# A weight ring of eight slots instead of ten, and H kept in SBUF through the expert stage

**Profiler page.** The page is one execution under the profiler, slowest core; times in us unless marked ns, Lnnn a source line. Parts: engine busy times, 40 slices in busy tenths (PEclk is TensorE's granted clock), DMA queues, the critical chain, the costliest instruction groups (busy, mean ns, idle before and its releaser), DMA issues. The chain is left out here.

```text
span 2607.6 us, 33904 instructions
## 1 busy us (share of the span) xinstructions
PE 2311.7 (89%) x13631; PEld 1314.0 (50%) x13631; DVE 827.6 (32%) x1648; ACT 496.3 (19%) x910; POOL 312.5 (12%) x267
## 2 busy tenths in 40 slices
PE   6999978889959999999956999969976999999976
PEld 4787535545445445545424666634544445545532
DVE  5642135553241111111143555552233111111106
ACT  2222123431100000000022444430110010000002
POOL 5252000001101101111011000001100111111102
PEclk9999987899959999999978999989987999999987
DMA  4100010010269999999765111101018999999947
GB/s 143 35 33 2 15 67 1 1 37 33 75 232 417 412 409 414 410 412 410 298 247 152 36 36 36 36 15 38 25 74 333 419 412 411 411 412 407 415 190 277
DMA packets 144488, 536.95 MB, mean 206 GB/s; under 512 B 38416, under 2 KB 61488, under 8 KB 127952
## 3 DMA queue, kind: packets, MB, share of 16 engines
q1 hardware_dynamic: 115696, 465.70, 45.3%
q0 software_dynamic: 13600, 40.65, 4.1%
q10 hardware_dynamic: 15040, 28.47, 3.1%
HBM read 500.76 MB, written 40.57 MB: 208 GB/s over the span
## 5 line engine op out<-in xcount | busy, mean ns | idle before, releaser
L1644 PE MATMUL l_main_pgu<-l_w_ring,l_ex_xT 128*64 128x256 f32 (+1 forms) x4992 | 483.1, 383 | 2.9 <-DVE l_ex_xT L1712 1.8
L1644 PEld LDWEIGHTS l_main_pgu<-l_w_ring,l_ex_xT 128*64 128x64 f32 (+1 forms) x4992 | 291.5, 129 | 184.2 <-issue 39.9
L1690 PE MATMUL l_main_py<-l_w_ring,l_ex_hT 128*64 128x512 f32 (+1 forms) x1248 | 239.3, 595 | 1.6 <-DVE l_ex_hT L1749 1.6
L1641 PE MATMUL l_main_pgu<-l_w_ring,l_ex_xT 128*128 128x512 f32 x384 | 176.3, 614 | 14.8 <-DMA l_w_ring<-in_l_moe_w_gate 14.8
L1041 PE MATMUL l_po<-w_out,y1T 128*128 128x512 f32 (+1 forms) x360 | 160.2, 602 | 17.7 <-PEq L2181 17.7
L1749 DVE COPY l_ex_hT<-l_main_ph 128x256 f32<-128x256 f32 (+1 forms) x78 | 36.3, 465 | 395.0 <-PE l_main_ph L1665 395.0
L2046 PE MATMUL lru_pr<-h2T,lru_wz 128*128 128x352 f32 (+1 forms) x480 | 143.5, 459 | 9.9 <-DMA lru_wax<-in_l_lru_w_x 9.9
L1745 DVE TENSOR_TENSOR l_ex_hid<-l_ex_sil,l_main_pgu 128x256 f32<-128x256 f32 (+1 forms) x78 | 36.1, 462 | 349.6 <-PE l_main_pgu L1644 268.2
L2051 PE MATMUL lru_pg<-h2T,lru_wz 128*128 128x352 f32 (+1 forms) x480 | 141.5, 455 | 0.0
L1690 PEld LDWEIGHTS l_main_py<-l_w_ring,l_ex_hT 128*64 128x64 f32 (+1 forms) x1248 | 71.5, 128 | 136.6 <-issue 129.6
L1948 PE MATMUL l_cps<-l_y,ident 128*128 128x512 f32 (+1 forms) x144 | 79.7, 714 | 57.7 <-DMA l_y<-expert_rows 57.6
(11 more groups left out here) (410 smaller groups left out, 2795.6 us busy)
## 6 DMA issues: line engine op xcount, KB each, us to landing
l_w_ring<-in_l_moe_w_gate SPq DMA_DIRECT2D x64, 2048.0 KB, 28.4
l_w_ring<-in_l_moe_w_up SPq DMA_DIRECT2D x64, 2048.0 KB, 28.1
l_w_ring<-in_l_moe_w_down SPq DMA_DIRECT2D x64, 2048.0 KB, 31.5
l_y<-expert_rows ACTq DMA_DIRECT2D x32, 512.0 KB, 8.4
h_rows<-H SPq DMA_DIRECT2D x24, 512.0 KB, 5.2
lru_wz<-in_l_w_in SPq DMA_DIRECT2D x20, 512.0 KB
H<-h_rows ACTq DMA_DIRECT2D x16, 512.0 KB, 6.0
w_in<-in_l_w_in SPq DMA_DIRECT2D x3, 2048.0 KB, 7.9
```

The costliest lines, as they stand in the source:

```text
L1641: last = pe.matmul(out[:], x[:, k, :], w[0][:, k, :], start=k == 0, stop=k == KD - 1)
L1644: last = pe.matmul(out[HALF * h + o:HALF * h + o + m, 0:256], x[:, k, it.at + o:it.at + o + m], w[n][:, k, 256 * h:256 * h + 256], start=k ...
L1690: last = pe.matmul(py[b][HALF * h + o:HALF * h + o + m, :], hT[:, c % 2, HALF * (c // 2) + o:HALF * (c // 2) + o + m], ws[n][:, c, 512 * h ...
```

**Old kernel.**

| quantity | value |
| --- | --- |
| time, median of 3 runs | 2614.16 us (2609.34 to 2614.36) |
| profiled execution, its own time | 2609.34 us |
| profiled execution, span | 2607.6 us |
| PE (TensorE) busy | 2311.7 us, 89% |
| DVE (VectorE) busy | 827.6 us, 32% |
| HBM read and written | 500.76 MB and 40.57 MB |
| loads of `l_w_ring`, gate, issue to landing, median | 28.4 us |
| loads of `H` from `h_rows` (`h1_dram`) | 16 of 512 KB, 6.0 us to landing |
| idle of PE ahead of L1948 (sum of y), ended by loads of `l_y` | 57.6 us, both layers |
| idle of PE ahead of L1641 (gate and up of a big item), ended by loads of the ring | 14.8 us, both layers |

**Computes.**

```python
for i in range(DEPTH):
    if i % 2 == 0:
        mix = _s5_diffattn_mixer(h, *mixers[i], lam_init=lam_init)
    else:
        mix = _rglru_mixer(h, *mixers[i])
    h = _layer_norm(ALPHA * h + mix, *norms[i][0]).astype(dt)
    h = _layer_norm(ALPHA * h + _hier_moe(h, *moes[i]), *norms[i][1]).astype(dt)

# in _hier_moe, for a block of tokens of expert e
    hid = jax.nn.silu(xblk @ w_gate[e]) * (xblk @ w_up[e])
    return hid @ w_down[e]
```

**Modification.**

`UNITS` goes from 10 to 8, so the ring takes 128 KB of each partition instead of 160, and the buffers of the expert stage end below `H`. The combination no longer reads `H` from DRAM; it uses what the projection left in SBUF, and the semaphores of those loads and the wait for them go. The number of units loaded during routing stays five, and the order of the work is the same.

```diff
-UNITS, EARLY_UNITS, HEAD_UNITS = 10, 6, 5
+UNITS, EARLY_UNITS, HEAD_UNITS = 8, 6, 5
...
     y_loaded = [sem(f"y_loaded{i}") for i in range(YB)]
-    h_loaded = [sem(f"h_loaded{i}") for i in range(NT)]
...
                 z = K.H[0:m, i, :]
-                dve.wait_ge(h_loaded[i], 16)
                 for h in range(2):
...
                 t0, m = TILES[i]
-                act.dma_start(K.H[0:m, i, :], K.h1_dram[t0:t0 + m, :]).then_inc(h_loaded[i], 16)
                 if i >= YB:
```

**Outcome.** New time over old: 1.0091, so slower.

| | before | after |
| --- | --- | --- |
| time, median of 4 runs | 2612.10 us (2609.34 to 2614.36) | 2638.21 us (2636.16 to 2640.43) |
| span of the profiled execution | 2607.6 us | 2633.5 us |
| loads of `l_w_ring` (gate, up, down), issue to landing, median | 28.4, 28.1, 31.5 us | 23.6, 21.1, 22.6 us |
| HBM read | 500.76 MB | 492.24 MB |

The ratio after to before is 1.0091, with a 95% interval of 1.0075 to 1.0107: the kernel became slower by 24 us (20 to 28). All twelve runs of the kernel after lie between 2629.95 and 2640.43 us, with a median of 2635.72 us; the four in the table lie in its slower half. The forecast was 2623 us in a range of 2608 to 2645: the direction held, and the size was too small by more than a factor of two.

What follows compares the result with a forecast made beforehand. The prediction took the expert stages to be bound by DMA transfers and TensorE at once. The ring's 12 us minus the combination's 3 gave 9 us slower, 2614 + 9 = 2623 us, range 2608 to 2645.

Steps and rivals of the forecast that it cites:

- the ring: Both expert stages: transfers with two units fewer queued leave the DMA engines idle, costing 4 to 8 us a layer, 12 in all.
- the combination: Combination without the reload of H: only the start and some waits are saved, 1.5 us a layer, 3 in all.
- the early pause: Expert stage, after SyncE's 24 us pause ending at 974.97 us: DMA engines idle some 4 us, paid in full.
- The count: Units still queued in layer 0's expert stage: 1 to 2 after 974.97 us, 0 to 1.5 at 1184.62 us.
- the late pause: Expert stage near 1184 us: DMA engines idle up to 10 us, mostly hidden by TensorE ending 18 us behind.
- slack: End of the expert stage: about 12 of the 18 us TensorE ends behind the transfers, mostly hiding late idle.

**Why the forecast had the direction right and the size wrong.**

**The main cause.** The kernel became slower by 0.91% (0.75 to 1.07%), because a ring of eight slots instead of ten lets the queue of weight transfers run dry twice in each expert stage, some 8 us each time. (A slot holds a unit, one load of 2 MB of weights, which takes about 5.1 us; SyncE issues a load when TensorE has released a slot.) With the ring alone cut to eight, and `H` still read back, the kernel took 2640.63 us against 2612.22 us, 1.15% more (0.89 to 1.41%). The forecast was 2623 us, 9 us slower: 12 us for the ring and 3 us back in the combination; measured were 24 us by the ratio and 26 us by the medians of four runs.

**Where the pauses come.** The forecast counted the loads still queued when a slot comes free, from the end of the transfers backwards, and named two places where two missing units would leave nothing: after the long pause of SyncE that ends at 975 us in the kernel before, and at 1185 us. Both were right. In the changed kernel the DMA share fell to 0.14 and 0.36 at 970 to 980 us, and to 0.81 over 1180 to 1220 us. A lead of eight units for only the first 60 units gave the first pause alone, for only the rest the second alone.

**How large the early pause is.** It was put at 4 us and measured 7.6 us in layer 0. The count was good to a unit or so: with two units of 5.1 us fewer and 7.6 us of idle, the estimate of 1 to 2 units left should have been 0.5. For the late pause the forecast had up to 10 us, and 8 us were measured. That it is paid for, since the transfers and TensorE are close to a balance, was right: with a lead of eight only for the first 60 units the kernel took 2626.80 us, about 15 us more, where the forecast had 8 for both layers.

**The step that failed.** The late pause of up to 10 us was held to be mostly hidden, since TensorE ends its stage 18 us behind the last transfer, of which about 12 us were counted as slack. That distance is the reserve at the end of the stage. What counts is the smallest reserve between the pause and the end, and the profile has it elsewhere, between four small items in a row and the next big one. (An item is a piece of work of an expert, a big one with up to 128 rows of tokens and a small one with up to 64.) A small item's three products take TensorE 10.9 us (3.62, 3.67 and 3.60), while its three units take 15.3 us to arrive, so the reserve melts. In the kernel before, the gate weights of that big item landed at 1211.2 us and its first product began at 1218.73 us: 7.5 us of reserve. In the changed kernel they landed at 1235.6 us, TensorE waited 4.38 us for them, and the sixteen matmuls behind the wait took 9.74 us instead of 7.13. From there to the end of the stage TensorE had no wait that it did not have before: that stretch took 84.3 us before and 86.9 us after, 2.6 us more by those sixteen matmuls, so the slack at the end bought nothing back. Of the 12 us charged for the ring 8 stood for the early pause and 4 for the late one, and with a lead of eight in the early or the late part alone some 15 and 14 us were measured. The 18 us shrank only to 15: transfers end about 1307 us and TensorE at 1322.5 us, by this row:

```profile
1300.00:1320.00 20.00, 19.18 (x152) 9.18 (x150) 2.97 (x6) 1.07 (x2) 2.53 (x3) 1.00 0.37 148
```

(It gives, of 20 us, TensorE's busy time 19.18 us, and last the granted clock, the DMA share 0.37 and the GB/s.) With a lead of eight only for the later units the kernel took 2626.06 us, about 14 us more (9 to 19), where the forecast had 0 to 8 for both layers. A reserve does exist at that place: a pause of 8 to 9 us cost a wait of 4.2 us there, and with nine slots one of 6.7 us cost none.

**What the sum left out.** Behind the waits of 4.2 and 4.4 us the next matmuls take longer, by 1.7 us (5.36 against 3.67) and 2.6 us; behind the latter the granted clock is 0.50, or 1.2 GHz. Over both layers the waits for the ring grew by 19.6 us and the stages by 28.1 us. The rest of 8.5 us is longer matmuls: the same matmuls kept TensorE busy for 1044.5 us in the two stages before and 1053.1 us after, at a mean granted clock of 0.99 and 0.98. The forecast had no term for it.

**Whether the two halves add up.** The lead of eight for the first 60 units and that for the rest add 15 and 14 us by the timed ratios, and eight slots for all units 30 us. By the lengths of the stages, in one profile each, it is 12.3 and 10.2 us against 26.7 with the reload kept and 28.1 with the change. The timed ratios are uncertain by 5 to 7 us either way, so it is open whether both pauses together cost more than the sum of the two.

**The combination.** It was forecast 3 us shorter, being bound by VectorE's 4.5 us a tile and not by transfers. After the change VectorE's tiles still come every 4.53 us. The traces show 6.7 us less in the two layers (152.9 us before, 146.2 us after), of which 2.8 us lie in a gap that varies among runs; four other kernels that read `H` back (nine slots, eight slots, and the two with a shorter lead in one part) had 149.4 to 155.8 us. The timed kernels with eight slots, with and without the reload, differ by 2.4 to 5 us in the medians and 6 us in the ratios, with intervals that overlap. The term had the right sign, and whether it is 3 or 6 us is open. The 57.6 us that TensorE idled ahead of the sums before were not on offer: 50.0 us of them remain, as nearly all of it is the gap between the stages.

**Rivals.** That placement in memory or the missing reload slowed the kernel is out: a lead of eight with ten slots in memory and all transfers of before costs 15 us for the first 60 units and 14 us for the rest, against 30 us with eight slots in memory. That any ring below ten costs the full amount is out too: nine slots took 2624.82 us, 0.51% more (0.33 to 0.69%).

**What to carry to other kernels.**

When a stage keeps both the DMA engines and the consumer near 100%, the depth of the prefetch ring is not spare memory. Count the transfers still queued at the end of each long hold of slots, in the order of the loads; the smallest count bounds the number of slots that can be given up, and here it was below one: nine slots already paused the transfers, by 2.8 and 6.7 us. The count is made on the old trace and is too hopeful where the consumer falls behind on the way. To say that a pause of the loader is hidden, look for the smallest reserve of the consumer between the pause and the end of the stage, where several cheap items have just followed each other, and not for the reserve at the end; and add the slower matmuls behind each new idle of some length (1.7 and 2.6 us behind 4.2 and 4.4 us here, none behind 2.0 us).

**What was not expected of the hardware.**

Behind a wait of 4.38 us of TensorE, amid a stage otherwise at full clock, the granted clock was 0.50 and sixteen matmuls took 9.74 us; behind a wait of 2.01 us sixteen of the same took 7.13 us. The mixer of layer 0, which the change does not touch, lasted until 567.4 to 573.6 us in six profiles, a spread of a quarter of the effect studied here; between two of them that lay 5 us apart the granted clock differed, 0.72 against 0.66 and 1.00 against 0.91 in two stretches of 20 us. That the clock moved those 5 us is not shown.

One core's transfers, nearly all of them reads of weights from HBM, ran at 400 to 421 GB/s over stretches of 40 us.
